# Squares of two pre-norms added over the chunks by Pool, and one matmul for their partition sum

## The edit

ScalarE's squares of the "f" and "mx" norms go, in float32, to two buffers in turn. Pool adds them over the chunks into a third float32 buffer with seven additions; the last one writes bfloat16. TensorE then sums that one tile over the partitions with one matmul. From the third chunk on, a square waits for the addition that read its buffer before. The other norms keep their squares and their matmuls. The four buffers lie in the memory that the eight had.

```diff
--- before.py
+++ after.py
@@ -55,6 +55,8 @@
             at(pl, n + 1, ("zst", z, m // 2))
         if z < 16:
             at(pl, n + 1, ("sq", "mx", z, m))
+            if m:
+                at(pl, n + 1, ("sa", "mx", z, m))
     if z == 16:
         return
     at(pl, 4 if tight else 10, ("fin", "mx", z))
@@ -140,6 +142,8 @@
     if s < NSTEP - 1:
         for m in range(8):
             at(pl, 30 if tight else 21 + m // 2 if s >= M0 - 1 else 16 + m, ("sq", "f", s + 1, m))
+        for m in range(1, 8):
+            at(pl, 30 if tight else 21 + m // 2 if s >= M0 - 1 else 16 + m, ("sa", "f", s + 1, m))
         at(pl, 30 if tight else 25, ("fin", "f", s + 1))
         for q in range(4):
             at(pl, 30 if tight else 26 + q, ("nr", "f", s + 1, q))
@@ -151,7 +155,8 @@
 
 def schedule():
 
-    out = [("xload", 0, m) for m in range(8)] + [("sq", "f", 0, m) for m in range(8)] + [("fin", "f", 0)]
+    out = [("xload", 0, m) for m in range(8)] + [("sq", "f", 0, m) for m in range(8)]
+    out += [("sa", "f", 0, m) for m in range(1, 8)] + [("fin", "f", 0)]
     out += [("nr", "f", 0, q) for q in range(4)]
     for s in range(NSTEP):
         side = side_pieces(s)
@@ -236,7 +241,7 @@
 
 
 SIGNALS = """gate up dhalf down yq ysq yend side sig gmul act lny rsy lno rso rs hn ya yb xls xcb at m1 m2 mt cv ix im hin
-scan hst yc osq oq mx ngm esd ex ese den rec pn dn2 ob c8a c8d nsk zero""".split()
+scan hst yc osq sqa oq mx ngm esd ex ese den rec pn dn2 ob c8a c8d nsk zero""".split()
 DMA_SIGNALS = (["c_vec", "c_idn", "c_wg", "c_mask", "c_tab", "xcp", "g_hn", "g_hp", "g_h", "g_z", "hnst", "tlst",
                 "hs0", "hs1", "w_lru", "w_in", "w_o", "w_A", "w_B", "w_2"] +
                ["xld%d%d" % (b, m) for b in range(2) for m in range(8)] + ["zst%d%d" % (b, q) for b in range(2) for q in range(4)] +
@@ -293,7 +298,10 @@
         y = sb("y", [128, 8, NT], F32)
         ring = [sb("ring%d" % i, [128, SLOT_ELEMS], BF16) for i in range(NSLOT)]
         sg = [sb("sg%d" % i, [128, NT], F32) for i in range(2)]
-        sqn = [sb("sqn%d" % i, [128, NT], BF16) for i in range(8)]
+        sq8 = sb("sq8", [128, 8 * NT], BF16)
+        sqn = [sq8[:, i * NT:(i + 1) * NT] for i in range(8)]
+        sqf = [sq8[:, 2 * i * NT:2 * (i + 1) * NT].bitcast(F32) for i in range(3)]
+        sqs = sqn[6]
         sqy = [sb("sqy%d" % i, [128, NT], BF16) for i in range(2)]
         rs_n = sb("rs_n", [128, NT], F32)
         rs_y = sb("rs_y", [128, NT], F32)
@@ -458,9 +466,13 @@
             def fin(kind, t):
                 n = width(kind)
                 bank = open_group("fin", kind, t)
+                if kind in ("f", "mx"):
+                    pe.wait_ge(*S["sqa"][kind, t, 7])
+                    pe.matmul(bank[:], lhsT=ones[:], rhs=sqs, start=True, stop=True).then_inc(*S["side"]("fin", kind, t))
+                    return
                 for kk in range(n):
                     pe.wait_ge(*S["osq"][kind, t, kk])
-                    ins = pe.matmul(bank[:], lhsT=ones[:], rhs=sqn[kk][:], start=(kk == 0), stop=(kk == n - 1))
+                    ins = pe.matmul(bank[:], lhsT=ones[:], rhs=sqn[kk], start=(kk == 0), stop=(kk == n - 1))
                 ins.then_inc(*S["side"]("fin", kind, t))
 
             def lp(t, c):
@@ -626,7 +638,10 @@
                     src = ycat[:, 4 + m, :]
                     ac.wait_ge(*freed("pv", t, 3))
                     ac.wait_ge(*freed("pv", t, 2))
-                ac.activation(out=sqn[m][:], in_=src, func=AF.Square).then_inc(*S["osq"](kind, t, m))
+                if kind in ("f", "mx") and m >= 2:
+                    ac.wait_ge(*S["sqa"][kind, t, max(m - 2, 1)])
+                dst = sqf[m % 2] if kind in ("f", "mx") else sqn[m]
+                ac.activation(out=dst, in_=src, func=AF.Square).then_inc(*S["osq"](kind, t, m))
 
             def fin(kind, t):
                 ac.wait_ge(*S["side"]["fin", kind, t])
@@ -756,7 +771,7 @@
                     ac.wait_ge(*S["hn"]["ln", i, 3])
                     ac.wait_ge(*S["hn"]["la", i, 3])
                 if i >= 3:
-                    ac.activation(out=sqn[m][:], in_=ps[4 + b][:], func=AF.Square).then_inc(*S["osq"]("o", i, m))
+                    ac.activation(out=sqn[m], in_=ps[4 + b][:], func=AF.Square).then_inc(*S["osq"]("o", i, m))
                     ac.activation(out=ycat[:, m, :], in_=ps[4 + b][:], func=AF.Copy).then_inc(*free[b]("op", i, m))
                     return
                 ac.activation(out=y[:, m, :], in_=ps[4 + b][:], func=AF.Copy)
@@ -1008,6 +1023,14 @@
             def lp(t, c):
                 position(("lp", t, c))
 
+            def sa(kind, t, m):
+
+                po.wait_ge(*S["osq"][kind, t, m])
+                if m > 1:
+                    po.wait_ge(*S["sqa"][kind, t, m - 1])
+                po.tensor_tensor(out=sqs if m == 7 else sqf[2], in0=sqf[0] if m == 1 else sqf[2], in1=sqf[m % 2],
+                                 op=ALU.add).then_inc(*S["sqa"](kind, t, m))
+
             def sources(i):
 
                 return (8 + i, 9 + i) if i < 3 else (8 + i, 9 + i, 11 + i)
@@ -1069,7 +1092,7 @@
                 cast_load(u)
             po.dma_start(out=wgb[:].rearrange("p a b -> p (a b)"), in_=wg_d[:, :]).then_inc(*S["c_wg"]("wgb"))
             po.wait_ge(*S["c_tab"]["table"])
-            does = {"gu": gu, "down": down, "lp": lp, "hg": hg, "hl": hl, "zg": zg, "xcopy": xcopy}
+            does = {"gu": gu, "down": down, "lp": lp, "sa": sa, "hg": hg, "hl": hl, "zg": zg, "xcopy": xcopy}
             for p in order:
                 if p[0] in does:
                     does[p[0]](*p[1:])
```

## The computation

```python
def rms_norm(x, g):
    y = xf * lax.rsqrt(jnp.mean(xf * xf, axis=-1, keepdims=True) + RMS_EPS)   # xf: x in float32
    return y * g

def swiglu(x, w_gu, w_down):
    gate, up = jnp.split(x @ w_gu, 2, axis=-1)          # D_FF = 2816
    return (jax.nn.silu(gate) * up) @ w_down

x = x + 0.5 * rms_norm(swiglu(rms_norm(x, ffn1_pre_g), ffn1_w_gu, ffn1_w_down), ffn1_post_g)
y = hybrid_mixer(rms_norm(x, mix_pre_g), ...)
x = x + rms_norm(y, mix_post_g)
x = x + 0.5 * rms_norm(swiglu(rms_norm(x, ffn2_pre_g), ffn2_w_gu, ffn2_w_down), ffn2_post_g)
```

## The kernel as it stood

| | |
|---|---|
| time, median of 3 runs | 3016.69 us (2903.84 to 3241.5) |
| profiled execution: its own time, span of its slowest core | 2886.36 us, 2884.8 us |
| spans of the 8 cores | 2847.2 to 2884.8 us |
| busy: PE, PEld, DVE, ACT, POOL | 90%, 40%, 54%, 50%, 5% of the span |
| chain of waits that ended last, by engine | PE 64%, DMA 14%, ACT 8%, DVE 6%, issue 6% |
| DMA queues | 47.8% and 25.2% of 16 engines' span |

### One profiled run, no edit

How to read it: one execution, slowest core, us unless ns; L and a number is a source line. 1 busy time by engine, 2 the same in 40 slices (tenths; PEclk the granted TensorE clock), 3 DMA queues, 4 the chain that set the end, 5 groups by cost and what they waited for, 6 DMA issues and landing times.

```text
span 2884.8 us, 41662 instructions; the slowest of 8 cores (2847.2 to 2884.8 us)
## 1 busy us (share of the span) xinstructions
PE 2609.6 (90%) x12120; PEld 1155.7 (40%) x12120; DVE 1549.5 (54%) x2468; ACT 1442.0 (50%) x2412; POOL 157.5 (5%) x243
## 2 busy tenths in 40 slices
PE   5799999999999999989998989889889897887897
PEld 2344444444444444434444434334334343343343
DVE  2235556554655655545555745756754657366352
ACT  2134554636364544445454774755753646546611
POOL 1110000000000000000000000000000000000000
PEclk9999999999999999999999999999999998898998
DMA  8999767797977889898989778467566573373443
GB/s 174 184 203 229 201 173 196 181 207 193 214 187 196 191 197 197 190 211 214 214 231 205 208 170 214 151 166 198 169 166 219 163 221 108 101 245 104 126 154 110
DMA packets 210618, 532.40 MB, mean 185 GB/s; under 512 B 29728, under 2 KB 48288, under 8 KB 207456
## 3 DMA queue, kind: packets, MB, share of 16 engines
q1 hardware_dynamic: 155952, 417.23, 47.8%
q0 software_dynamic: 54448, 112.51, 25.2%
HBM read 549.88 MB, written 127.66 MB: 235 GB/s over the span
## 4 chain that ended last, share of the span: by engine, by line
PE 64%; DMA 14%; ACT 8%; DVE 6%; issue 6%; SPq 0%; ACTq 0%; DVEq 0%; POOL 0%; POOLq 0%
PE ps L447 19%; PE ps L415 17%; PE ps L423 16%; DMA s_ring<-bgu 7%; PE ps L400 7%; DMA s_ring<-wgu 2%; PE ps L463 2%; DVE s_sg L794 1%; ACT L682 1%; DMA s_ring<-wd 1%; DMA bgu<-s_ring 1%; DVE s_hseq L885 1%; PE ps L433 1%; ACT s_sqn L629 1%; ACT s_a_t L677 1%
## 5 line engine op out<-in xcount | busy, mean ns | idle before, releaser
L415 PE MATMUL ps<-s_hnf,s_ring 128*128 128x512 bf16 x3168 | 776.8, 388 | 69.7 <-DMA s_ring<-bgu 39.8
L423 PE MATMUL ps<-s_hnf,s_ring 128*128 128x512 bf16 x3168 | 754.3, 381 | 0.0
L447 PE MATMUL ps<-s_act,s_ring 128*128 128x512 bf16 x3168 | 720.7, 384 | 33.7 <-DVE s_act L800 21.6
L794 DVE SCALAR_TENSOR_TENSOR s_sg<-s_sg,ps 128x512 f32<-128x512 f32 x396 | 271.7, 686 | 699.0 <-ACT s_sg L586 698.7
L586 ACT ACTIVATE s_sg<-ps 128x512 f32<-128x512 f32 x396 | 235.7, 596 | 602.2 <-PE ps L415 600.5
L415 PEld LDWEIGHTS ps<-s_hnf,s_ring 128*128 128x128 bf16 x3168 | 307.8, 99 | 473.8 <-issue 140.9
L447 PEld LDWEIGHTS ps<-s_act,s_ring 128*128 128x128 bf16 x3168 | 308.6, 99 | 420.5 <-issue 67.0
L423 PEld LDWEIGHTS ps<-s_hnf,s_ring 128*128 128x128 bf16 x3168 | 311.9, 98 | 379.8 <-issue 11.7
L800 DVE TENSOR_TENSOR s_act<-ps,s_sg 128x512 bf16<-128x512 f32 x396 | 273.8, 691 | 98.2 <-PE ps L423 79.0
L400 PE MATMUL ps<-s_hnm,s_ring 128*128 128x512 bf16 x832 | 197.7, 383 | 10.5 <-DVE s_hnm L848 6.8
L594 ACT ACTIVATE s_y<-ps 128x512 f32<-128x512 f32 x144 | 85.2, 591 | 236.2 <-PE ps L447 234.1
(11 more groups left out here) (124 smaller groups left out, 1990.5 us busy)
## 6 DMA issues: line engine op xcount, KB each, us to landing
s_ring<-bgu SPq DMA_DIRECT2D x297, 512.0 KB, 6.4
s_ring<-bd SPq DMA_DIRECT2D x216, 352.0 KB, 4.1
s_ring<-bwin SPq DMA_DIRECT2D x114, 256.0 KB, 4.2
s_X<-xs SPq DMA_DIRECT2D x104, 256.0 KB, 4.8
s_ring<-bguB SPq DMA_DIRECT2D x44, 512.0 KB, 4.9
s_ring<-wgu POOLq DMA_DIRECT2D x33, 512.0 KB, 12.9
z_save<-s_X SPq DMA_DIRECT2D x32, 512.0 KB, 10.1
bgu<-s_ring SPq DMA_DIRECT2D x22, 512.0 KB, 7.6
```

The source lines that it names most:

```text
L415: ins = pe.matmul(bg[:], lhsT=w[:, kk * 256:kk * 256 + 128], rhs=hnf[s % 2][:, kk, :], start=(kk == 0), stop=(kk == 7))
L423: ins = pe.matmul(bu[:], lhsT=w[:, kk * 256 + 128:kk * 256 + 256], rhs=hnf[s % 2][:, kk, :], start=(kk == 0), stop=(kk == 7))
L447: ins = pe.matmul(ps[m % 4][:], lhsT=w[:, kk % HJ * 128:(kk % HJ + 1) * 128], rhs=act[:, kk, :], start=(kk == 0), stop=(kk == NJ - 1))
L794: ve.scalar_tensor_tensor(out=sg[j % 2][:], in0=sg[j % 2][:], scalar=1.0, in1=ps[2 * (j % 2)][:], op0=ALU.add, op1=ALU.mult).then_inc(*S[" ...
```

## On the chip

New time over old: 1.0157, so slower.

The changed kernel took 2940.21 us, median of 4 runs (2931.44 to 2943.39), against 2960.27 us for the kernel before in the same measurement (2882.7 to 3241.5, 4 runs). The ratio is 1.0157, 95% interval 1.0084 to 1.0231. Measured a second time it was 1.0162 (1.0094 to 1.0230). So the change made the kernel slower by 1.6%, about 46 us of some 2890 us.

What follows compares the result with a forecast made beforehand. TensorE was taken to bound the kernel where the change acts; 47 us saved, less 10 us for Pool and about 10 us for weights, gave a net gain of about 25 us: 2880 us, range 2835 to 3020.

Steps and rivals of the forecast that it cites:

- so Pool stays hidden: Regular passes: the last square is two groups ahead of the sum, so Pool's additions cost TensorE no wait there.
- The rival that was named: Pool's 238 adds hold up VectorE's operations on two SBUF tiles: 60 us, ScalarE's waits as much, near 2950 us; slower 0.15.
- The other 31 sums save 47 us: Of 34 norm sums, all but three save seven matmuls of 0.215 us, 1.51 us each; 47 us together.
- three sums: The first pass's sum and the two at the ends of the crowded passes, paced by the squares, gain nothing.
- About 2 us: Pool's last add costs this in each of three square-paced sums and the two crowded mixer sums; 10 us together.
- TensorE will wait more for weights, about 10 us: DMA is full (share 1.01) in the first stretch, the mixer norm's squares, so about 10 us of the gain goes back.

## Review

### Why the prediction was wrong

The forecast was a gain of about 25 us, 2880 us, with 0.77 for a change within 2%. The measured ratio was 1.0157 (2940.21 us): slower. (2880 us is about 25 us below the fastest of the three runs that were known then, 2903.84 us; below the profiled 2886.36 us it would have been 2861.) The main cause: Pool's float32 additions read SBUF, and VectorE's operations with two SBUF inputs that start during one wait until it is over, and the other way round. With every addition replaced by a write of the same length (1380 against 1374 ns) and all waits kept, the ratio fell from 1.016 to 1.0039; with additions put behind the old eight matmuls, used by nobody, the old kernel rose to 1.0138. Of the 0.026 between the kernel with the matmuls simply taken out (0.9906) and the change (1.0162) the reads are 0.012; the rest is that squares and sums now wait for a Pool instruction at all, and for one of over 1 us. The steps, one by one:

- **The step that failed is "so Pool stays hidden": in regular passes the last square is two groups ahead of the sum, and the sum of gains put nothing for Pool there.** Pool's result was in time in passes 1 to 10: TensorE waited for it at 9 of 34 sums, the very first one and eight from pass 11 on. But what VectorE did beside the additions was not hidden. TensorE's wait for the convolution's result (xcb) rose from 10.3 to 23.4 us and that for act, the input of the down matmuls, from 21.6 to 28.4 us. Pass 2, which gains 3.1 us when the matmuls are simply taken out, gained 1.3 us with the change. In passes 11 to 14 the result itself came late: at the FFN norm's sum TensorE waited 6.2 to 7.9 us for Pool in each, where it had waited 1.9 to 2.6 us for the last squares before (core 0).
- **The rival that was named, and given too small a chance, is what happened.** The prediction gave Pool's hold on VectorE's two-tile operations as the strongest way to be slower, at 2950 us, and gave slower by over 2% a chance of 0.15. The mechanism was right. Its price was too high: the difference between additions and fills, 0.012 of 2890 us or 36 us, is 0.15 us per addition, and the rival had reckoned with 0.25 us for TensorE and as much again for ScalarE. That 2950 us lies close to the measured time is luck, since about as much was lost by waits that it did not count. The Trainium skill (SBUF — State Buffer, Who interferes with whom) states that a VectorE instruction with two SBUF inputs contends with a GpSimd instruction that reads SBUF and not with one that only writes it. The traces agree: the scaling of y took 743 ns before, 1056 ns with additions and 743 ns with fills, and the product that takes one input from PSUM kept 691 to 692 ns throughout.
- **"The other 31 sums save 47 us" was too much.** With the seven matmuls of each sum taken out and no Pool instruction at all, the ratio is 0.9906, about 27 us. TensorE's busy time falls by 45 us, and its wait for squares rises from 74.3 to 96.7 us. Only three sums had been counted as paced by the squares. The sums of the FFN norm in passes 11 to 14 are too: there TensorE comes to the sum while ScalarE still has the recurrence's functions before the last two squares, it waited 1.9 to 2.6 us for them before and 3.7 to 4.8 us with the matmuls out, so those ran inside that wait. Passes 11 to 13 took 593.6 us before and 594.6 without the matmuls. That the forecast's net gain of 25 us is near these 27 us is luck too: it had taken 20 us off for Pool and for the weights, and not for the squares.
- **"About 2 us" for Pool's part at the ends of the crowded passes was right for the chain and left out the reads.** From the last matmul of the norm before to the one that closes this sum it was 14.7 us before; with Pool filling and not reading it was 17.2 us, 2.5 more; with the additions it is 21.3 us, another 4.1. These are the lines of before for the end of pass 15 on core 0 (timeline of PE: start, us, then in brackets the idle time before), and below them the one matmul of the kernel after:

```profile
2484.99 1.89 PE L463 MATMUL ps<-s_sqn,s_ones 128*128 128x512 bf16 x8
2491.37 0.58 PE L463 MATMUL ps<-s_sqn,s_ones 128*128 128x512 bf16 x1 [4.49 <-ACT s_sqn L629]
2492.83 0.58 PE L463 MATMUL ps<-s_sqn,s_ones 128*128 128x512 bf16 x1 [0.88 <-ACT s_sqn L629]
...
2501.58 0.59 PE L463 MATMUL ps<-s_sqn,s_ones 128*128 128x512 bf16 x1 [0.87 <-ACT s_sqn L629]
```

```profile
2564.16 0.58 PE L471 MATMUL ps<-s_sq,s_ones 128*128 128x512 bf16 x1 [21.27 <-POOL s_sq L1031]
```

  Before, one square came every 1.46 us and its matmul ran in the gap to the next, so seven of eight cost nothing. After, the hold-up stretches VectorE's pair of operations from 1.46 to 2.1 us a chunk on average, and the squares with it.
- **"TensorE will wait more for weights, about 10 us" was near in size, and its reason is open.** The reason given was that the DMA engines are full. Without Pool instructions these waits grew by 4 us only (54.5 to 58.5 us for all weights, mean of the 8 cores). With fills of 0.1 us in place of the additions, and the same number of matmuls and the same VectorE time, they were 75.9 us, the ratio was 0.9965 instead of 0.9906, and passes 4 to 10 took 949.9 us instead of 934.1. So it costs about 17 us (6 to 28 by the intervals) that squares and sums go through Pool at all. These passes are where Pool issues casting DMAs, and the traces show the cast of position 21 issued 3.3 us after its gate's matmuls instead of 0.5 us. That this delay makes the longer waits is argued, not shown, and one run speaks against it: with the additions alone behind the old matmuls the cast is issued 3.8 us after them, and TensorE waits 57.7 us for weights.
- **A Pool instruction of full length in the chain costs about 21 us more**, from 0.9965 to 1.0039. By the passes' times, one execution each, 16.9 of 17.0 us lie in passes 11 to 17, where the squares end late: passes 11 to 13 take 601.1 us instead of 594.3, pass 16 231.3 instead of 228.7.

The account of the ratio, each step measured: matmuls out, 0.9906; squares and sums through Pool with 0.1 us each, 0.9965; with 1.38 us each, 1.0039; and with reads, 1.0162. The intervals of the four ratios are 0.002 to 0.007 wide on either side, so each of the three costs is there, but their order is not certain: the reads come out at 0.012, the length at 0.007, the way through Pool as such at 0.006.

### What to carry to other kernels

Pool is not a free engine beside a busy VectorE: before giving it elementwise work, look whether VectorE's operations of that stretch take two inputs from SBUF, and price every Pool instruction that reads at up to its own length on VectorE's path (1.26 us alone here; a scaling of 0.743 us took 1.33 us at the median when it started inside one). Count matmuls as saved only where TensorE would otherwise have moved on: those that run between late arrivals of their inputs are free already, and one matmul at the end waits just as long. An engine that also issues DMAs issues them later when it is made to wait for something new (3.3 us instead of 0.5 here); see whether somebody waits for them.

### What the runs showed of the hardware that was not expected

- VectorE's recorded duration contains the time that it is held up, so its busy time rises with no instruction added (1549.5 to 1653.7 us). Group means of the same line, before and after, show it at once; the mark is a line whose durations spread upward from a fixed value (scaling of y: 743 ns, and up to 1.78 us when it starts inside an addition), with ends at a fixed time after Pool's (0.544 to 0.579 us).
- A write by Pool holds up one kind of operation too. The first step of the convolution, a scaling with one SBUF tile, took 540 ns before, 701 ns with fills of 1.38 us by Pool and 544 ns with fills of 0.1 us. The Trainium skill (SBUF — State Buffer, Who interferes with whom) says that such scalings can use the port pair shared with GpSimd, and this agrees. Its group's line with the long fills, and that with the short ones below it:

```profile
L878 DVE TENSOR_SCALAR s_xc<-s_xl,s_vec 128x512 f32<-128x512 f32 x64 | 44.9, 701 | 1.3
```

```profile
L878 DVE TENSOR_SCALAR s_xc<-s_xl,s_vec 128x512 f32<-128x512 f32 x64 | 34.8, 544 | 1.3
```

- TensorE's granted clock was 0.50, the lower of its two levels (1.2 of 2.4 GHz), where TensorE had stood idle for 21.27 us at the end of pass 15; the single matmul there took 0.58 us, against 0.38 us for the same one at clock 1.00 inside a pass. In the change TensorE spent 230 us at the lower level, mean of the 8 cores, against 197 us with the matmuls taken out and no Pool instruction. Its busy time for as many matmuls was 2561.5 against 2552.6 us, so the clock accounts for 9 us of the difference between the two at most.
